# The MLP norm's factor moves to the down projection's residual add, its squares and the head norm's eps term to GpSimd

## The edit

MLP norm: the bf16 copy of a tile takes no factor and follows the residual add (`res1`). The squares are made on GpSimd in f32, later, during the up projection, and folded from 1024 to 128 columns by three adds; VectorE sums the four tiles' 128 columns, and one Ln and one Exp on ScalarE make the factors (now 1/(mean + eps), the square) for all four. The residual add of the down projection multiplies by the factor. Head norm: the matmul with the expanded eps term goes, and with it its expansion on GpSimd; instead GpSimd adds the term to the squares, 32 partitions at a time, in four adds of 128 columns behind `osq`. The pace of the steps in the fill is set anew, and head 6 of a chunk has its `ms` and what follows two slots later.

```diff
@@ -31,13 +31,14 @@
 O_HB2 = (43520, 44544)
 O_FRC = 43520
 O_RL = 31232
+O_JY, O_PY = 33280, 85504
 O_H2T = 45568
 O_QD = (49664, 50176)
 O_KD = (50688, 52736)
 O_V = (54784, 56832)
 O_UT = 58880
 O_OT = (75264, 79360)
-O_L, O_D, O_CE, O_EE, O_CX, O_EX, O_C = 83456, 83968, 84224, (84480, 84736), 84992, (85504, 86016), 86528
+O_L, O_D, O_CE, O_EE, O_CX, O_C = 83456, 83968, 84224, (84480, 84736), 84992, 86528
 NRING = 4
 O_RING = 88064
 OVN = O_RING + NRING * 4096
@@ -61,9 +62,9 @@
 B_S, B_O = 4, 5
 LAG = 2
 NU = 64
-PACE = dict(na=6, nd=14, nt=24, left=1, nh=4, na3=6, nd3=10, nt3=24)
-D_ALL = dict(... ms=4, mln=...)
-D_FIRST = dict(D_ALL, ... ms=5, mln=...)
+PACE = dict(nd=6, nt=16, nh=4, nd3=4, nt3=15, ny=20, nl=104)
+D_ALL = dict(... ms=4, late6=2, mln=...)
+D_FIRST = dict(D_ALL, ... ms=5, late6=2, mln=...)
 
 
 class Order:
@@ -260,13 +261,18 @@
                 wdone((g, "at", j // 4), "attn", g, j)
             yield 4
 
-        def norm_a(tt):
+        def cast(tt):
+            put("hby", g, tt)
+
+        def square(tt):
             put("sqy", g, tt)
-            put("lny", g, tt)
-            put("rsy", g, tt)
-
-        def norm_d(tt):
-            put("hby", g, tt)
+            for i in range(3):
+                put("hfy", g, tt, i)
+
+        def norm():
+            put("smy", g)
+            put("lny", g)
+            put("rsy", g)
 
         def tr(tt):
             b = fb()
@@ -319,13 +325,10 @@
                 if tt == 3:
                     wdone((g, "out", ch), "outp", g, tt, ch)
                 yield tick(4)
-            na, nd, nt = (PACE["na"], PACE["nd"], PACE["nt"]) if tt < 3 else (PACE["na3"], PACE["nd3"], PACE["nt3"])
-            defer(na, lambda tt=tt: norm_a(tt))
-            defer(nd, lambda tt=tt: norm_d(tt))
+            nd, nt = (PACE["nd"], PACE["nt"]) if tt < 3 else (PACE["nd3"], PACE["nt3"])
+            defer(nd, lambda tt=tt: cast(tt))
             defer(nt, lambda tt=tt: tr(tt))
             later.sort(key=lambda e: e[0])
-        while len([e for e in later]) > PACE["left"]:
-            yield tick(4)
         for f in range(PACE["nh"]):
             up_half(f, 0)
             yield tick(4)
@@ -334,16 +337,19 @@
         for f in range(PACE["nh"]):
             up_half(f, 1)
             yield tick(4)
+        for tt in range(4):
+            defer(PACE["ny"] * (tt + 1), lambda tt=tt: square(tt))
+        defer(PACE["nl"], norm)
         for f in range(PACE["nh"], 32):
             w = wuse(g, "up", f // 4)
             b = fb()
             put("up_a", g, f, by=0, w=w, b=b)
-            yield 4
+            yield tick(4)
             put("up", g, f, 2, w=w, b=b)
             evict(f, 2, b)
             if f % 4 == 3:
                 wdone((g, "up", f // 4), "up", g, f, 2)
-            yield 4
+            yield tick(4)
         for ch in range(2):
             for pair in ((0, 1), (2, 3)):
                 banks = {tt: fb() for tt in pair}
@@ -363,7 +369,7 @@
         if g + 1 < NTC * nseq:
             put("y_out", g, sem="yst", by=16)
 
-    FILL_COST = 8 * 12 + 64 + 6 + 16 + 6 + 256 + 256
+    FILL_COST = 8 * 12 + 64 + 32 + 224 + 256
 
     def load_qk(H):
         put("q_in", H, sem="qd%d" % (H % 2), by=16)
@@ -400,7 +406,7 @@
             at(b + D["cln"], lambda H=H: put("cln", H))
             at(b + D["csub"], lambda H=H: put("csub", H))
             at(b + D["cexp"], lambda H=H: put("cexp", H))
-            at(b + D["ceps"], lambda H=H: (put("ceps", H), put("oex", H)))
+            at(b + D["ceps"], lambda H=H: (put("ceps", H)))
             at(b + D["cx"], lambda H=H: put("cx", H))
             at(b + D["cmm"], lambda H=H: put("cmm", H))
             at(b + D["ccp"], lambda H=H: put("ccp", H))
@@ -411,11 +417,12 @@
                 at(t, lambda gp=gp: (put("comb1", gp), put("comb1", gp + 1), put("comb2", gp), put("comb2", gp + 1)))
                 at(t + D["pv"], lambda gp=gp: (put("pv", gp), put("pv", gp + 1)))
             last = b + D["comb"] + (every * 6) // 8 + D["pv"]
-            at(last + D["ob"], lambda H=H: (put("ob", H), put("osq", H)))
-            at(last + D["ms"], lambda H=H: put("ms", H))
+            at(last + D["ob"], lambda H=H: (put("ob", H), put("osq", H), put("oep", H)))
+            late6 = D["late6"] if h == 6 else 0
+            at(last + D["ms"] + late6, lambda H=H: put("ms", H))
             if h < 7:
-                at(last + D["mln"], lambda H=H: norm_tail(H))
-                at(last + D["onorm"], lambda H=H: put("onorm", H))
+                at(last + D["mln"] + late6, lambda H=H: norm_tail(H))
+                at(last + D["onorm"] + late6, lambda H=H: put("onorm", H))
         H7 = 8 * g + 7
         nslot = D["gates"] + 16
         if more or s + 1 == nseq:
@@ -948,9 +955,7 @@
                 elif kind == "ms":
                     H, = key
                     take(B_S, "mln", H)
-                    pe.wait_ge(*after("oex", H))
-                    pe.matmul(bank(B_S), lhsT=ones, rhs=ovb(O_EX[H % 2], 512), start=True, stop=False)
-                    pe.matmul(bank(B_S), lhsT=onesm, rhs=ovb(O_SQ, 512), start=False, stop=True)._wait_ge(*after("osq", H)).then_inc(S["ms"], 1)
+                    pe.matmul(bank(B_S), lhsT=onesm, rhs=ovb(O_SQ, 512), start=True, stop=True)._wait_ge(*after("oep", H)).then_inc(S["ms"], 1)
                 elif kind == "pv":
                     gp, = key
                     H, j = gp // 8, gp % 8
@@ -1146,7 +1151,7 @@
                 elif kind == "ceps":
                     H, = key
                     if H > 1:
-                        act.wait_ge(*after("oex", H - 2))
+                        act.wait_ge(*after("oep", H - 2))
                     act.activation(out=ovf(O_EE[H % 2], 256), in_=ovf(O_L, 256), func=AF.Exp, bias=lneps, scale=2.0)._wait_ge(*after("cln", H)).then_inc(S["ceps"], 1)
                 elif kind == "ccp":
                     H, = key
@@ -1166,16 +1171,14 @@
                     j, gi = t // 2, t % 2
                     act.activation(out=ovf(O_UT + t * 1024, 1024), in_=bank(a["b"]), func=AF.Sigmoid, bias=bg[:, 8 * gi + j:8 * gi + j + 1],
                                    scale=1.0)._wait_ge(*after("gate", g, t)).then_inc(S["gsig"], 1)
-                elif kind == "sqy":
-                    g, tt = key
-                    act.activation(out=ovb(O_HB2[tt % 2], 1024), in_=ovf(O_X1 + tt * 2048, 2048), func=AF.Square,
-                                   accum_out=col(14 + tt % 2))._wait_ge(*after("res1", g, tt, 1)).then_inc(S["sqy"], 1)
                 elif kind == "lny":
-                    g, tt = key
-                    act.activation(out=col(16 + tt % 2), in_=col(14 + tt % 2), func=AF.Ln, bias=epsc, scale=1.0 / DM)._wait_ge(*after("sqy", g, tt)).then_inc(S["lny"], 1)
+                    g, = key
+                    if g > 0:
+                        act.wait_ge(*after("res2", g - 1, 1, 3))
+                    act.activation(out=sm[:, 18:22], in_=sm[:, 14:18], func=AF.Ln, bias=epsc, scale=1.0 / DM)._wait_ge(*after("smy", g)).then_inc(S["lny"], 1)
                 elif kind == "rsy":
-                    g, tt = key
-                    act.activation(out=col(16 + tt % 2), in_=col(16 + tt % 2), func=AF.Exp, scale=-0.5)._wait_ge(*after("lny", g, tt)).then_inc(S["rsy"], 1)
+                    g, = key
+                    act.activation(out=sm[:, 18:22], in_=sm[:, 18:22], func=AF.Exp, scale=-1.0)._wait_ge(*after("lny", g)).then_inc(S["rsy"], 1)
                 elif kind == "relu_a":
                     n = 512 if key[2] == 2 else 256
                     if a["before"]:
@@ -1187,7 +1190,7 @@
                 if kind == "set_eps":
                     v.memset(epsc, EPS).then_inc(S["set_eps"], 1)
                 elif kind == "set_lneps":
-                    v.memset(lneps, math.log(EPS)).then_inc(S["set_lneps"], 1)
+                    v.memset(lneps, math.log(4.0 * EPS)).then_inc(S["set_lneps"], 1)
                 elif kind == "lam_p1":
                     v.tensor_tensor(out=ovf(0, 256)[:, 0:64], in0=lams[:, 0, :], in1=lams[:, 1, :], op=ALU.mult)._wait_ge(S["const2"], 16).then_inc(S["lam_p1"], 1)
                 elif kind == "lam_p2":
@@ -1345,10 +1348,16 @@
                     if tt == 0 and ch == 0:
                         v.wait_ge(*after("x1_in", g))
                     v.tensor_tensor(out=ovf(xo, 1024), in0=bank(a["b"]), in1=ovf(xo, 1024), op=ALU.add)._wait_ge(*after("outp", g, tt, ch)).then_inc(S["res1"], 1)
+                elif kind == "smy":
+                    g, = key
+                    if g > 0:
+                        v.wait_ge(*after("lny", g - 1))
+                    v.reduce_sum(out=sm[:, 14:18], in_=ovf(O_PY, 1024).rearrange("p (t c) -> p t c", t=4), axis=AX.X)._wait_ge(*after("hfy", g, 3, 2)).then_inc(S["smy"], 1)
                 elif kind == "hby":
                     g, tt = key
-                    v.tensor_scalar(out=ovb(O_HB2[tt % 2], 1024), in0=ovf(O_X1 + tt * 2048, 2048), scalar1=col(16 + tt % 2), scalar2=None,
```

(45 more changed lines are left out.)

## The computation

```python
def rmsnorm(x, g):
    xf = x.astype(jnp.float32)
    y = xf * lax.rsqrt(jnp.mean(xf * xf, axis=-1, keepdims=True) + EPS)
    return (y * g.astype(jnp.float32)).astype(x.dtype)

def encoder_layer(x, ...):
    h = rmsnorm(x, g_mix)
    q, k, v, f = split(h @ w_in)          # q, k: rmsnorm per head, then rotary
    o = diff_attention(q, k, v, lam)      # softmax 1 - lam * softmax 2, (B, H, S, 128)
    o = rmsnorm(o, g_sub) * (1.0 - lambda_init)
    attn_out = o @ w_attn_br
    four_out = real(fft2(f)) @ w_four_br
    gates = sigmoid(h @ w_gate + b_gate)
    x = x + (gates[0] * attn_out + gates[1] * four_out) @ w_out
    h2 = rmsnorm(x, g_mlp)
    u = jnp.square(jax.nn.relu(h2 @ w_up))
    return x + u @ w_down
```

## Baseline

| | |
|---|---|
| device time, median of 3 runs | 4263.69 us |
| profiled execution, slowest core | span 4275.2 us, clock 0.974 |
| cores of die 0, median | 4264.0 us, clock 0.977 |
| cores of die 1, median | 4256.0 us, clock 0.981 |
| TensorE busy | 4004.1 us (94%) |
| VectorE busy | 2452.2 us (57%) |
| ScalarE busy | 2639.0 us (62%) |
| GpSimd busy | 722.0 us (17%) |
| chain that ended last | PE 82%, DVE 7%, ACT 5%, issue 3%, DMA 2%, POOL 1% |

### Profiler output for the unedited kernel

How to read it: one execution, slowest core, us unless ns; L and a number is a source line. 1 busy time by engine, 2 the same in 40 slices (tenths; PEclk the granted TensorE clock), 3 DMA queues, 4 the chain that set the end, 5 groups by cost and what they waited for, 6 DMA issues and landing times.

```text
span 4275.2 us, 71545 instructions; the slowest of 8 cores (4249.0 to 4275.2 us)
## 1 busy us (share of the span) xinstructions
PE 4004.1 (94%) x24968; PEld 1764.6 (41%) x25356; DVE 2452.2 (57%) x4023; ACT 2639.0 (62%) x3697; POOL 722.0 (17%) x663
## 2 busy tenths in 40 slices
PE   6996899999999998999999999999899999999999
PEld 3442344444444443444444444444344444444444
DVE  3674565564654586646556465458664655646552
ACT  4568776665666476657666576547665766657630
POOL 0573400000000272000000000037200000000000
PEclk9987899999999999999999999999999999999999
DMA  9669886535435424353353543542435335353353
GB/s 239 130 129 167 156 196 163 188 140 172 147 122 187 157 93 151 118 206 123 124 209 120 178 145 118 204 142 97 157 118 205 129 129 190 118 206 123 118 185 136
DMA packets 183660, 655.15 MB, mean 153 GB/s; under 512 B 13984, under 2 KB 84896, under 8 KB 137632
## 3 DMA queue, kind: packets, MB, share of 16 engines
q1 hardware_dynamic: 129456, 566.67, 38.5%
q0 software_dynamic: 53872, 83.89, 9.9%
HBM read 602.27 MB, written 115.34 MB: 168 GB/s over the span
## 4 chain that ended last, share of the span: by engine, by line
PE 82%; DVE 7%; ACT 5%; issue 3%; DMA 2%; POOL 1%; SPq 0%; another core or an unknown queue 0%; DVEq 0%; ACTq 0%; POOLq 0%
PE pall L1051 16%; PE pall L1039 14%; PE pall L930 9%; PE pall L974 7%; PE pall L963 7%; PE pall L858 6%; PE pall L910 5%; PE pall L941 4%; PE pall L985 4%; ACT sb_ov L1134 2%; PE pall L1005 2%; PE pall L996 2%; PE pall L1028 1%; DVE sb_ov L1313 1%; DVE sb_ov L1317 1%
## 5 line engine op out<-in xcount | busy, mean ns | idle before, releaser
L1134 ACT ACTIVATE sb_ov<-pall 128x1024 bf16<-128x1024 f32 x1536 | 1505.1, 1020 | 650.4 <-PE pall L930 638.4
L1051 PE MATMUL pall<-sb_ov 128*128 128x512 bf16 x3033 | 716.1, 379 | 5.5 <-issue 5.2
L1039 PE MATMUL pall<-sb_ov 128*128 128x512 bf16 x2688 | 635.6, 380 | 5.6 <-DVE sb_ov L1359 5.6
L1313 DVE TENSOR_TENSOR sb_ov<-sb_ov 128x1024 bf16<-128x1024 bf16 x768 | 498.9, 690 | 164.2 <-ACT sb_ov L1155 164.2
L930 PE MATMUL pall<-sb_ov 64*128 64x512 bf16 x3072 | 498.6, 392 | 53.7 <-ACT sb_ov L1134 46.3
L1317 DVE TENSOR_TENSOR sb_ov<-sb_ov 128x1024 bf16<-128x1024 bf16 x768 | 494.0, 683 | 0.0
L1401 POOL TENSOR_TENSOR sb_ov<-sb_ov 128x512 bf16<-128x512 f32 x96 | 100.0, 1041 | 2199.3 <-DVE sb_ov L1322 2199.3
L1051 PEld LDWEIGHTS pall<-sb_ov 128*128 128x128 bf16 x3072 | 287.0, 98 | 391.4 <-issue 67.8
L1039 PEld LDWEIGHTS pall<-sb_ov 128*128 128x128 bf16 x2688 | 250.3, 98 | 345.9 <-issue 65.0
L963 PE MATMUL pall<-sb_ov 128*128 128x512 bf16 x1348 | 368.3, 392 | 24.9 <-issue 22.2
L910 PE MATMUL pall<-sb_ov 128*128 128x512 bf16 x1536 | 382.3, 394 | 0.2
(11 more groups left out here) (124 smaller groups left out, 4561.0 us busy)
## 6 DMA issues: line engine op xcount, KB each, us to landing
sb_ov<-wb_up SPq DMA_DIRECT2D x96, 1024.0 KB, 4.8
sb_ov<-wb_down SPq DMA_DIRECT2D x96, 1024.0 KB, 5.0
sb_ov<-k_s SPq DMA_DIRECT2D x96, 512.0 KB, 5.1
sb_ov<-wb_g SPq DMA_DIRECT2D x48, 1024.0 KB, 6.6
sb_ov<-v_s SPq DMA_DIRECT2D x96, 512.0 KB, 4.6
sb_ov<-x SPq DMA_DIRECT2D x48, 512.0 KB, 6.5
sb_ov<-wb_at SPq DMA_DIRECT2D x24, 1024.0 KB, 6.0
sb_ov<-x POOLq DMA_DIRECT2D x12, 2048.0 KB, 10.7
```

The lines of the kernel that those rows point to most:

```text
L1039: r = pe.matmul(bank(b), lhsT=ovb(wlo + k * 512 + (f % 4) * 128, 128), rhs=hT(O_H2T)[:, :, k, :], start=k == 0, stop=k == 7)
L1051: r = pe.matmul(bank(b), lhsT=ovb(O_UT + f * 512 + tt * 128, 128), rhs=ovb(wlo + f8 * 512, 512), start=f == 0, stop=f == 31)
L1134: act.activation(out=ovb(lo, 2048).rearrange("p (m u c) -> p m u c", m=2, u=2)[:, :, u, :], in_=pall[:, b:b + 2, :], func=AF.Exp, scale=0. ...
L1313: v.tensor_tensor(out=two, in0=two, in1=ovb(O_C, 512).unsqueeze(1).to_broadcast([128, 2, 512]), op=ALU.mult).then_inc(S["comb1"], 1)
```

## Expected

The prediction took TensorE to set the pace and summed 4264 - 20 (head norm matmul) - 20 (transposes' waits) - 5 (scores' waits) + 7 (allowance for costs) = 4226 us, between 4208 and 4248.

## Measured

The kernel now needs 3.5% more time.

The kernel after the change takes 4410.91 us (median of 4 runs, 4408.93 to 4413.1), against 4263.69 us before: a ratio of 1.0347, 95% interval 1.0334 to 1.036. It is 147 us slower, where 38 us of gain was forecast. The chip sometimes runs a die at a lower clock whatever the kernel, and such runs are left out of every comparison here, so that some ratios rest on two runs of a kernel (with one such run counted, the median before would be 4264.92 us).

The account below looks back on a forecast made before the run.

Parts of the forecast that it names:

- TensorE sets the pace: Inside one chunk's attention, TensorE is busy 98.6 of 100 us, so a matmul taken away counts nearly in full.
- One matmul a head less gives 20 us: Head norm: dropping the first of two matmuls saves 0.21 us of TensorE each, 20 us over 96 heads.
- The transposes' 26.6 us of waits come back: MLP norm: transposes wait 26.6 us for the scaled copy; following the residual add alone, about 20 us returns.
- The scores' waits for exponentials fall by 5 us: Attention scores: ScalarE loses 50.8 us of work, which may take 5 us off the 46.3 us wait.
- I allow 7 us for all this: Allowance of 7 us for head squares queued on GpSimd, VectorE multiplies slowed beside it, and the dearer residual add.
- 6 us of VectorE for the residual add with a factor: Residual add with a factor: 0.06 us dearer, 6 us of VectorE that TensorE hardly sees.
- the rival that was written down: Two heads' norms a chunk queue behind GpSimd's tiles, costing TensorE 72 us; ends near 4291 us; slower given 0.05.
- GpSimd's time was also set at 190 us: GpSimd's 48 squares of 1024 columns with three halvings: estimated 4 us a tile, some 190 us in all.

## Review

### Why the prediction was wrong

The main cause is the squares and halvings on GpSimd. With the whole change but without any squares (and without the halvings and VectorE's 12 sums of 0.68 us) the stretch between the first and the last transposes of the MLP norm takes 3587.2 us on one core; with them on GpSimd it takes 3723.2 us, 136 us more, and the whole kernel is 147 us slower than before. The kernel before, with nothing but such squares and halvings added on GpSimd, is 107 us slower (ratio 1.0251).

How it costs: GpSimd works 249 us on the squares and halvings, and VectorE's operations with two inputs in SBUF stretch beside it, two combinations of 128x1024 from 1.29 to 2.99 us, a head's normalisation from 0.75 to 2.44 us, where they met a square of 1024 columns. An operation whose one input is in PSUM kept its 0.68 us. The Trainium skill, page "SBUF — State Buffer", section "Who interferes with whom", says that a VectorE instruction with two SBUF inputs contends with a GpSimd instruction that reads SBUF, that the holder keeps the ports for its whole instruction, and that one with at most one SBUF input outside the two-port modes does not contend. The trace agrees, with these numbers: each stretched time is near the sum of the operation by itself and the 1.89 us of the square. No run here separates a lock from another form of sharing. TensorE pays since it works in order: on core 4 the PV matmuls, which take VectorE's combinations, wait 98 us for VectorE, a wait that was not there before. In one such gap, of 2.38 us on the slowest core, the clock fell to 0.50 and stayed there for about 7 us. On core 4 the clock over the whole span is 0.974 instead of 0.981, so by an estimate 4395.0 x 0.026 less 4253.9 x 0.019, about 33 us more, is clock not granted. The two together, 131 us, are near the 136. This is a rough account: some of the lower clock falls into the waits themselves and is counted twice, and the waits of the scores, 80.7 us there against 70.6 without squares, come on top. Which operation of TensorE pays depends on the order of the steps: in the kernel before with the squares added, it was the up projection, which waited 71.0 us for its evictions, and the PV matmuls waited 4.2.

Point by point:

- TensorE sets the pace, so its waits are what counts: right. It was also the reason why a slower VectorE was dear.
- One matmul a head less gives 20 us: right in mechanism, too large in size. The kernel before with only the head norm's part changed measured 0.9977 of before, about 10 us (1 to 18 by the interval), and 14 us in the stretch.
- The transposes' 26.6 us of waits come back, about 20 us: the wait did fall, to 4.7 us, but the time was not won. With the whole change but no squares the stretch is 3587.2 us, with the head norm's part alone 3572.1, so the MLP norm's part without its squares loses 15 us instead of gaining 20. With the transposes moved up, the output projection's matmuls wait 15.4 us for VectorE's residual adds, where they waited 5.8, and the half-width up matmuls 9.0 us, where they waited 1. TensorE has new waits beside the one taken away; the largest, of the scores, is the next point.
- The scores' waits for exponentials fall by 5 us since ScalarE has less to do: wrong. They went from 46 to 82 us. ScalarE's load does bear on them: with the new pace of the fill they are 99.0 us with the squares on ScalarE and 70.6 us with no squares anywhere. But even those 70.6 us are 24 more than the 46.4 with the head norm's part alone and the old pace, so the pace took more than the load gave. With the squares on ScalarE, restoring the old pace of the fill took these waits from 99.0 to 58.9 us, and the stretch down by 30 us. A thinner fill that lets TensorE reach the scores before the exponential has freed the bank would explain it, but that is not shown, and which of the three edits of the pace does it was not tried.
- "I allow 7 us for all this": this is the step that failed. The term was to cover a head's squares queueing behind a tile's on GpSimd, VectorE's multiplies slowed beside GpSimd, and 6 us of VectorE for the residual add with a factor. The queue cost 3.4 us, as much as with the head norm's part alone, so the rival that was written down (heads queueing for 72 us) did not come. The squares and halvings cost 136 us, by way of the slowed VectorE as told above. The row for it was at hand, two combinations that took 1.75 us where only the tail of one GpSimd operation ran beside the first, but it was not multiplied by GpSimd's new time, nor followed to the PV matmuls that stand three slots behind the combinations. The size of 7 us has no working. GpSimd's time was also set at 190 us and measured 249: the square came as estimated, at 2.12 us, but halvings of 512, 256 and 128 columns take 1.52, 0.90 and 0.64 us.

### What to carry to other kernels

Before work goes to an idle GpSimd, look in the trace at what VectorE does beside it: pairs of operations with two SBUF inputs more than doubled in time here where they met a square, and since TensorE takes their results in order, 249 us of "free" work cost 136 us. Work on an idle engine has a price in the engine beside it; a share of busy time doesn't show it, two rows of one operation, with and without the neighbour, do. When a wait is taken away by moving steps up in a common order, check what now stands in front of the next step of the same engine.

### What was unexpected of the hardware

Short gaps brought the clock down: in the stretch at 1173 us of the kernel after, TensorE had stood for waits of 1.12, 0.54 and 0.70 us with work between them, and inside the next, of 2.38 us, the clock went to 0.50. It stayed there for about 7 us. Two PV matmuls took 1.01 us there, against 0.59 us at 1165.84.

GpSimd's small operations are dear for their size, by the profile's spans, which are rough on this engine: 32x128 in bf16 takes 0.46 us and 128x1024 in f32 2.12 us on average, so three halvings (3.1 us) cost more than the square they fold. The groups of GpSimd in after, core 4:

```profile
L1421 POOL TENSOR_TENSOR sb_ov<-sb_ov 32x128 bf16<-32x128 bf16 x384 | 178.3, 464 | 30.6
L1434 POOL TENSOR_TENSOR sb_ov<-sb_ov 128x1024 f32<-128x1024 f32 x48 | 101.8, 2122 | 50.6 <-DVE sb_ov L1350 42.2 <-POOL sb_ov L1439 5.2
...
L1439 POOL TENSOR_TENSOR sb_ov<-sb_ov 128x512 f32<-128x512 f32 x48 | 72.8, 1516 | 6.9
L1439 POOL TENSOR_TENSOR sb_ov<-sb_ov 128x256 f32<-128x256 f32 x48 | 43.3, 902 | 6.9
L1439 POOL TENSOR_TENSOR sb_ov<-sb_ov 128x128 f32<-128x128 f32 x48 | 30.8, 641 | 7.2 <-POOL sb_ov L1439 0.4
```
